# A hybrid attention layer on eight cores: later evacuations in ScalarE's queue, bias rows in long runs, gates moved forward

**Trace summary.** One profiled execution on the slowest core, in us unless ns is written; L12 is line 12 of the kernel. 1 busy time (PEld: TensorE's weight loads), 2 busy tenths in 40 slices (PEclk: granted clock), 3 DMA queues, 4 the chain that ended last, 5 costly groups with the idle time before them and its releaser, 6 DMA issues.

```text
span 4129.4 us, 55814 instructions; the slowest of 8 cores (4090.3 to 4129.4 us)
## 1 busy us (share of the span) xinstructions
PE 3747.8 (91%) x20740; PEld 1832.5 (44%) x20740; DVE 1803.5 (44%) x1813; ACT 1006.3 (24%) x1665; POOL 261.4 (6%) x297
## 2 busy tenths in 40 slices
PE   4888888697984999999998999999999999999996
PEld 3444545355451444444443444444444444444442
DVE  4667777587775333344442333333222322232232
ACT  5565565343442011122221111111001000000010
POOL 0000000000000111012210000000000000000000
PEclk9999999899996999999999999999999999999998
DMA  7344555799885444767779555656567455555565
GB/s 239 87 103 111 115 114 108 102 141 125 133 99 167 153 153 153 249 216 243 240 246 228 204 207 181 229 184 223 180 193 216 178 189 208 192 188 201 173 227 201
DMA packets 429658, 732.97 MB, mean 178 GB/s; under 512 B 332736, under 2 KB 333120, under 8 KB 359888
## 3 DMA queue, kind: packets, MB, share of 16 engines
q1 hardware_dynamic: 383216, 530.09, 43.4%
q0 software_dynamic: 27744, 163.66, 15.7%
q10 hardware_dynamic: 18432, 35.66, 2.8%
HBM read 567.77 MB, written 81.85 MB: 157 GB/s over the span
## 4 chain that ended last, share of the span: by engine, by line
PE 78%; DMA 9%; issue 4%; ACT 4%; DVE 4%; SPq 1%; POOL 0%; ACTq 0%; DVEq 0%; POOLq 0%
PE ps L78 78%; DMA WT<-W 3%; ACT kp L78 2%; DVE lg L78 2%; ACT W L78 1%; DMA out<-zf 1%; SPq L78 1%; DMA Llo<-Ls 1%; DMA mixs<-ost 1%; DMA OTh<-OTs 1%; DVE zf L78 0%; DMA wst<-wqkv_t 0%; DMA ffs<-ost 0%; DVE wbf L78 0%; DMA xs<-x 0%
## 5 line engine op out<-in xcount | busy, mean ns | idle before, releaser
L78 PE MATMUL ps<-u2T,wbf 128*128 128x512 bf16 x5632 | 1218.0, 379 | 9.5 <-DMA u2T<-u2s 9.5
L78 PE MATMUL ps<-uT,wbf 128*128 128x512 bf16 x4096 | 929.6, 382 | 0.0
L78 PEld LDWEIGHTS ps<-u2T,wbf 128*128 128x128 bf16 x5632 | 551.5, 98 | 675.7 <-issue 12.7
L78 DVE CAST wbf<-wst 128x2048 bf16<-128x2048 f32 x429 | 538.3, 1280 | 510.9 <-PE ps L78 415.5
L78 PEld LDWEIGHTS ps<-uT,wbf 128*128 128x128 bf16 x4096 | 398.0, 99 | 466.5 <-issue 14.9
L78 PE MATMUL ps<-wbf,aT 128*128 128x512 bf16 x2464 | 532.3, 379 | 3.1 <-DVE aT L78 2.2
L78 DVE TENSOR_TENSOR aT<-ps,sg 128x512 bf16<-128x512 f32 x176 | 121.5, 691 | 769.1 <-PE ps L78 769.1
L78 PE MATMUL ps<-kT,qT 128*128 128x512 bf16 (+3 forms) x640 | 187.1, 361 | 216.1 <-DVE lg L78 106.0
L78 PEld LDWEIGHTS ps<-wbf,aT 128*128 128x128 bf16 x2464 | 240.9, 98 | 294.6 <-issue 4.8
L78 DVE TENSOR_TENSOR_SCAN Pr<-kp 128x2047 bf16<-128x2047 f32 (+15 forms) x128 | 309.9, 2421 | 138.1 <-ACT kp L78 133.0
L78 ACT ACTIVATE sg<-ps 128x512 f32<-128x512 f32 x176 | 104.1, 597 | 969.7 <-PE ps L78 969.6
(11 more groups left out here) (82 smaller groups left out, 2107.6 us busy)
## 6 DMA issues: line engine op xcount, KB each, us to landing
wst<-wfg_t SPq DMA_DIRECT2D x88, 1024.0 KB, 7.5
wst<-wfu_t SPq DMA_DIRECT2D x88, 1024.0 KB, 5.3
wst<-wfd_t SPq DMA_DIRECT2D x88, 1024.0 KB, 5.2
wst<-wg_t SPq DMA_DIRECT2D x61, 1024.0 KB, 6.3
wst<-wqkv_t POOLq DMA_DIRECT2D x42, 1024.0 KB, 7.3
wst<-wo_t SPq DMA_DIRECT2D x32, 1024.0 KB, 7.8
wst<-wb_t SPq DMA_DIRECT2D x31, 1024.0 KB, 9.5
xs<-x SPq DMA_DIRECT2D x16, 1024.0 KB, 11.6
```

The lines of the kernel that those rows point to most:

```text
L78: ins = getattr(eng, meth)(**kw)
```

**Timings so far.**

- median of 3 runs: 4160.7 us (4138.52 to 4522.47)
- the profiled execution: 4130.97 us
- its span on the slowest core: 4129.4 us (cores from 4090.3)
- TensorE busy: 3747.8 us, 91%
- VectorE busy: 1803.5 us, 44%
- ScalarE busy: 1006.3 us, 24%
- TensorE's mean granted clock, slowest core: 0.968

**Computes.**

```python
u = rms_norm(x, g_pre)
q_sb, k_sb, v_sb, q_fx, k_fx, v_fx, f_logit, g_sb, g_fx = split(u @ w_in)
# branch A, 8 heads: stick-breaking attention
z = q_blk @ k.T * HEAD_DIM ** -0.5
w = sigmoid(z[t, s]) * prod_{s<j<t} (1 - sigmoid(z[t, j]))      # s < t
# branch B, 8 heads: softmax with a cumulative forget bias
cum = cumsum(log_sigmoid(f_logit + b_forget))
p = softmax(q_blk @ k.T * HEAD_DIM ** -0.5 + cum_q - cum_k)      # s <= t
merged = sigmoid(g_sb) * (o_sb @ w_branch_sb) + sigmoid(g_fx) * (o_fx @ w_branch_fox)
h = x + rms_norm(merged @ w_out, g_post)
out = h + rms_norm(swiglu(rms_norm(h, g_ffn_pre)), g_ffn_post)
```

**Patch.**

1. Evacuations of projections and of PV go through defer. In the attention loop they are put in a list evq with the step that made them. In the stick-breaking stage the list is worked off behind X_sb of the next step, in the forgetting stage ahead of X_fox; a group that takes a bank anew works off that bank's entry first (take_bank).
2. Ls is laid out head by head, so loadL reads one run of 1024 values where it read eight runs of 128. The columns of the forget logits, the bias tile and the constant that adds up the blocks follow that layout. The loads for the first two forgetting heads are issued in step 4 of the loop; their buffers are allocated ahead of kp.
3. weight(g) counts 300 units beside the columns, was 150. PV is emitted in groups of eight products, one group per step.
4. The first head's q, k and v buffers move to the top of SBUF. In head 15, after four empty items, the filler holds 12 halves of gate products for (c, j) = (0, 0), (0, 1), (1, 0) of the first half of positions; ScalarE copies them unactivated to tiles sg in the place of those buffers. Their weights and that of (1, 1) join the stream at head 14.
5. P5 runs the gates two column blocks ahead of the branches, with 12 gate tiles; the first P5 skips the three gates that are done and applies their sigmoid in place. The weight list `back` follows that order.

```diff
     G["OTs"] = nc.dram_tensor("OTs", [2 * NH, DH, S], BF16).ap()
-    G["Ls"] = nc.dram_tensor("Ls", [NB, NH, 128], F32).ap()
...
         return (q_, k_, v_)
 
+    m_q = al.mark()
+    al.top = al.LIMIT - 6 * S
     qkv = [mk_qkv(0)]
-    m_q = al.mark()
+    al.top = m_q
+    al.LIMIT -= 6 * S
...
-        calls = [("matmul", dict(out=bF[:, blk * 8:(blk + 1) * 8], lhsT=uTs(k, blk * 128, (blk + 1) * 128),
+        calls = [("matmul", dict(out=bF[:, blk:128:NB], lhsT=uTs(k, blk * 128, (blk + 1) * 128),
...
+    evq = []
+    clock = {"t": 0, "row": 0, "step": 0, "defer": False}
+
+    def run_evq(bank=None, before=1 << 30):
+        for it in list(evq):
+            if it[2] < before and (bank is None or it[0] == bank):
+                evq.remove(it)
+                it[1]()
+
+    def take_bank(i):
+        run_evq(bank=i)
+        return banks[i]
+
+    def defer(bank, fn):
+        if clock["defer"]:
+            evq.append((bank, fn, clock["step"]))
+        else:
+            fn()
...
                     if a == 0:
-                        st_["b"] = pb[cnt["p"] % 2]
+                        st_["i"] = cnt["p"] % 2
+                        st_["b"] = take_bank(st_["i"])
                         cnt["p"] += 1
...
                     if a == 1:
-                        kb.op(ACT, "activation", dict(out=dst.t[:, tc * 512:(tc + 1) * 512], in_=bt[:, :],
-                                                      func=AF.Copy, scale=sc), writes=[br_, dst.r])
+                        defer(st_["i"], lambda: kb.op(ACT, "activation", dict(
+                            out=dst.t[:, tc * 512:(tc + 1) * 512], in_=bt[:, :], func=AF.Copy, scale=sc),
+                            writes=[br_, dst.r]))
...
+    fx = {"Lhi": Slot(kb, "Lhi", [128, 1024], F32, dma=True),
+          "Llo": [Slot(kb, f"Llo{i}", [128, 1024], F32, dma=True) for i in range(2)]}
...
-        fx["Lhi"] = Slot(kb, "Lhi", [128, 1024], F32, dma=True)
-        fx["Llo"] = [Slot(kb, f"Llo{i}", [128, 1024], F32, dma=True) for i in range(2)]
-        fx["hi"] = -1
-        fx["lo"] = -1
 
     def loadL(h, part):
         if h >= NH:
             return
         sl = fx["Lhi"] if part else fx["Llo"][h % 2]
-        src = Ls[8 * part:8 * part + 8, h:h + 1, :].rearrange("b h t -> h b t").broadcast_to([128, 8, 128])
-        kb.dma(POOL, sl.ds, sl.t[:, :].rearrange("p (b t) -> p b t", b=8), src, reads=[L_res], writes=[sl.r])
+        src = Ls[h:h + 1, 8 * part:8 * part + 8, :].rearrange("h b t -> h (b t)").broadcast_to([128, 1024])
+        kb.dma(POOL, sl.ds, sl.t[:, :], src, reads=[L_res], writes=[sl.r])
...
-        while pvq and any(p[2] is WTr[e][r] for p in pvq):
+        while any(p[2] == e for p in pvq):
             pvq.pop(0)[1]()
...
         if r == 0:
-            for rr in range(4):
-                pvq.append((clock["t"] + LAG, (lambda: PV(hx, c)) if rr == 3 else (lambda: None), WTr[e][rr]))
-
-    def PV(hx, c):
+            st_ = {}
+            for b0 in range(0, 4 * c + 4, 8):
+                pvq.append((clock["t"] + LAG, lambda b0=b0: PV(hx, c, b0, st_), e, hx))
+
+    def PV(hx, c, b0, st_):
         e = c % 2
         V = qkv[hx % 2][2]
-        bO, rO = banks[6 + cnt["o"] % 2]
         n = 4 * c + 4
+        if b0 == 0:
+            st_["i"] = 6 + cnt["o"] % 2
+            st_["o"] = Ost[cnt["o"] % 2]
+            cnt["o"] += 1
+            st_["b"] = take_bank(st_["i"])
...
+                      for b in range(b0, min(b0 + 8, n))], reads=[V.r] + WTr[e], writes=[rO])
+        if b0 + 8 >= n:
+            ost = st_["o"]
+
+            def ev():
+                kb.op(ACT, "activation", dict(out=ost.t[:, :], in_=bO[:, :], func=AF.Copy), writes=[rO, ost.r])
+                kb.dma(POOL, ost.ds, OTs[hx, :, c * 512:(c + 1) * 512], ost.t[:, :], reads=[ost.r], writes=[OT_res[hx][c]])
+            defer(st_["i"], ev)
...
-        return b - a + 150
+        return b - a + 300
...
+    def pre_gates():
+        while any(p[3] < 2 * NH - 1 for p in pvq):
+            pvq.pop(0)[1]()
...
+        for s_ in qkv[0]:
+            al.kill(s_.r)
+        for i in range(6):
+            sgT.append(Slot(kb, f"sg{i}", [128, 512], F32))
...
+                def f(tc=tc, a=a):
+                    if not sgT:
+                        pre_gates()
+                    if tc == 0 and a == 0:
+                        st_["w"] = ws.use()
+                    w = st_["w"]
+                    if a == 0:
+                        st_["i"] = cnt["p"] % 2
+                        st_["b"] = take_bank(st_["i"])
+                        cnt["p"] += 1
+                    bt, br_ = st_["b"]
...
+                    if a == 1:
+                        sg = sgT[2 * gi + tc]
+                        defer(st_["i"], lambda: kb.op(ACT, "activation", dict(out=sg.t[:, :], in_=bt[:, :], func=AF.Copy),
+                                                      writes=[br_, sg.r]))
+                out_.append(f)
+        return out_
...
             items = k_ + q_ + v_
+        else:
+            items = [lambda: None] * 4 + sum([gate_pre_items(gi) for gi in range(3)], [])
         if hx == 0:
             items[2:2] = gits
-        if hx == 2 * NH - 1:
-            for n_ in range(4):
-                c, j = divmod(n_, 3)
-                ws.add((wg_t[c], wg_t[KC + c], wb_t[c])[j], wbf[n_])
-            ws.pump()
-        return Filler(items, 24 * 150 + 17408)
+        if hx == 2 * NH - 2:
+            for n_, (c, j) in enumerate(gseq + [(1, 1)]):
+                ws.add(wg_t[c + j * KC], wbf[n_])
+        return Filler(items, 24 * 300 + 17408)
 
     filler = new_filler(0)
     filler.burst(1)
     Zp(0)
     Zp(1)
+    clock["defer"] = True
     for g in range(G_):
         hx = pieces[g][0]
+        clock["step"] = g
...
+        if g == 4:
             loadL(0, 1)
             loadL(0, 0)
             loadL(1, 0)
         if hx < NH:
             X_sb(g)
+            run_evq(before=g)
         else:
+            run_evq(before=g)
             X_fox(g)
...
             if pieces[g + 2][0] != pieces[g + 1][0]:
                 filler.flush()
+                run_evq()
                 filler = new_filler(pieces[g + 2][0])
...
         clock["t"] += weight(g)
-        while pvq and pvq[0][0] <= clock["t"]:
+        if pvq and pvq[0][0] <= clock["t"]:
             pvq.pop(0)[1]()
+    filler.flush()
     for f_ in late:
         f_()
     while pvq:
         pvq.pop(0)[1]()
+    run_evq()
+    clock["defer"] = False
...
-        for c in range(KC):
-            back += [wg_t[c], wg_t[KC + c], wb_t[c]]
+        for c in range(KC + 2):
+            back += [wg_t[c + j * KC] for j in range(2) if c < KC] + ([wb_t[c - 2]] if c >= 2 else [])
...
+        sv = al.top
+        al.top = al.LIMIT - 12 * 2048
+        sg = list(pre)
+        low = [Slot(kb, f"sg{6 + i}", [128, 512], F32) for i in range(6)]
+        if not sg:
+            sg = [Slot(kb, f"sg{i}", [128, 512], F32) for i in range(6)]
+        sg += low
+        al.top = sv
...
-        for c in range(KC):
-            for j in range(2):
-                w = ws.use()
...
-                    tsl = (t0 + tc * 512, t0 + (tc + 1) * 512)
...
+        for s_ in pre:
+            kb.op(ACT, "activation", dict(out=s_.t[:, :], in_=s_.t[:, :], func=AF.Sigmoid), writes=[s_.r])
+
+        def tile(c, j, tc):
+            return sg[(4 * c + 2 * j + tc) % 12]
+
+        def gate(c, j):
...
+        def branch(c):
...
                     bt, br_ = banks[4 + 2 * j + tc]
+                    s_ = tile(c, j, tc)
                     kb.group(PE, [("matmul", dict(out=bt[:, :], lhsT=w.t[:, j * NH + k, :],
...
+
+        for c in range(KC + 2):
+            for j in range(2):
+                if c < KC and not (pre and (c, j) in gseq):
+                    gate(c, j)
+            if c >= 2:
+                branch(c - 2)
...
-    P5(0, merged, OTh, nofill)
+    P5(0, merged, OTh, nofill, sgT)
...
-    before = (j % 8 == s % 8) & (j // 8 < s // 8)
+    before = (j // NB == s // NB) & (j % NB < s % NB)
```

More of the change, by code:

```diff
@@ L504, in g1_ @@
                                              op0=ALU.add), reads=[za.r, mx.r], writes=[cumL.r])
-            kb.dma(POOL, cumL.ds, Ls.rearrange("b h t -> (b h) t"), cumL.t[:, :], reads=[cumL.r], writes=[L_res])
+            kb.dma(POOL, cumL.ds, Ls.rearrange("h b t -> (h b) t"), cumL.t[:, :], reads=[cumL.r], writes=[L_res])
         return g0, [g1_]
@@ L653, in _emit @@
     late = []
-    clock = {"t": 0, "row": 0}
     LAG = 5000
@@ L685, in turn @@
         if r == 0:
-            for rr in range(4):
-                pvq.append((clock["t"] + LAG, (lambda: PV(hx, c)) if rr == 3 else (lambda: None), WTr[e][rr]))
-    def PV(hx, c):
+            st_ = {}
+            for b0 in range(0, 4 * c + 4, 8):
+                pvq.append((clock["t"] + LAG, lambda b0=b0: PV(hx, c, b0, st_), e, hx))
+    def PV(hx, c, b0, st_):
         e = c % 2
         V = qkv[hx % 2][2]
-        bO, rO = banks[6 + cnt["o"] % 2]
         n = 4 * c + 4
```

(46 more changed lines are left out.)

36 lines of the change are left out of this document (20 added, 16 removed).

**Predicted.** Attention bound by no full engine but by waits at joints, TensorE filling the time from 1673 us on; terms 63 + 26 + 40 + 7 + 25 = 161 off 4130.97 give 3970, plus 10: 3980 us (3915 to 4065).

**After the run.** The kernel now needs 5.4% less time.

The changed kernel is faster: its time is 0.946 of before (95% interval 0.932 to 0.959) and, measured again, 0.948 (0.941 to 0.956). Its runs took 3905.95 to 3947.88 us and, the second time, 3912.69 to 3935.56, with 3918.24 for the profiled execution; before has 4138.52 to 4160.7 and 4119.43 to 4147.45.

What follows compares the result with a forecast made beforehand.

Steps and rivals of the forecast that it cites:

- A: Stick-breaking stage: evacuations one step later cut TensorE's 103 us wait for W; 63 us (10 to 103), 67 a head.
- B: Before the forgetting stage: bias loads issued at step 4 end VectorE's waits for Lhi and Llo; 26 us (20 to 29).
- C: Forgetting stage: bias rows in 4 KB runs instead of eight of 512 B land in about 4 us; 40 us (0 to 61).
- E: Merge: gates two columns in front fill TensorE's wait for OTh; 25 us (15 to 28).
- I leave 40 of the 103: Stick-breaking stage: 40 of TensorE's 103 us wait for W stay, as two engines so near each other never mesh fully.
- the cast would just not wait: Early bias loads on POOL's queue: if slow, three take about 50 us, when the next weight's cast is due; no cost.
- the first rival: Forgetting stage: bias load stays slow through many partitions reading one address; C gives 0, time 4020; chance 0.22.
- Part D: Around the last head: earlier weight stream removes the 13.31 us stall, gates use TensorE's idle; net 7 us (0 to 13).
- I take off 3: Merge: 3 us off the 28 us of gate products, for weight loads sharing the transfers with OTh.
- The scans: Stick-breaking stage rival: scans set the pace through two kp buffers, heads near 74, A gives 10, time 4033; chance 0.15.
- The projection bank: Rival: PSUM bank held about 2 us longer makes TensorE wait; gain gone at 0.9 us each, 4232 at 1.4; chance 0.04.
- The small one: Attention: output matmuls due too early, before their transposes; TensorE waits some 2 us a head, 30 in all.

Runs made afterwards that it cites:

- x_deferonly: The kernel before plus the later evacuations alone: stick-breaking stretch 506.5 us (before 612.6), forgetting stretch 489.5, as before.
- x_two: The kernel before plus the later evacuations and the new bias layout, nothing else: stretches 495.2 and 428.1 us, span 3929.3.
- x_late: The changed kernel with the first three bias loads back at the change of branch, new layout kept: stick-breaking and forgetting stretches 501.4 and 416.9 us.
- x_pitch: The changed kernel with bias rows in eight runs of 512 B, 640 B apart: stick-breaking and forgetting stretches 491.0 and 415.0 us.
- x_after_again: The changed kernel itself, unedited, profiled a second time as base of comparison: 3918.24 us.
- x_short: The changed kernel with the old bias layout (eight 512 B runs, 4096 B apart), early loads kept: stick-breaking and forgetting stretches 530.3 and 479.5 us.
- x_nopre: The changed kernel without gate products beside the last head: last head 62.8 us, merge's first half 339.7 (changed kernel 64.0 and 340.4).
- x_othfirst2: The changed kernel with the first merge's weight loads from column 3 on held until OTh is complete, pump ahead dropped: 3894.9 us, 0.942 of before.
- x_w150: The changed kernel with the old filler weights, 150 for 300: stretches 487.0 and 412.9 us, span 3902.4.

**Why the forecast was right, and where not.**

The forecast was 3980 (3915 to 4065), faster. Of the six runs behind the times above three lie inside, at its low end, and three 0.5 to 9 us below it; 161 us were summed, about 200 came between the two profiles. That this is inside at all is partly luck: A, B and C brought more than their terms, and had E not fallen 21 us short, most of the runs would lie below the range. C's gain came although its cause was named wrongly, since the new layout changed the right thing along with the wrong one. By its steps:

**Part A, 63 us: mechanism right, mis-sized.** Measured 81 to 106. The failed term is "I leave 40 of the 103", argued from two engines near to each other that never mesh: 2.8 us were left, and heads 1 to 6 run at 59.4 to 64 us (median 60.6), not 67. TensorE's 62.4 a head without its wait, taken as a floor, was too high as well: it is busy 464 us of eight heads, 58 each, 94% of the stage. VectorE's 58.6 was the better floor.

**Parts B and C, 26 + 40: 20 us short, cause of C wrong.** The layout brings 73 us (x_deferonly to x_two) and the early issue 13 (x_late), 86 for 66. In the forgetting stretch the layout brings 61.4, which was the bound of C and not its value; of this, 9 are the wait for Llo that B had counted (10.4 in x_deferonly, 1.1 in x_two). The load takes 5.3 and 6.7 us where C took 4. C's reason, "runs of 4 KB instead of eight of 512 B", is refuted by x_pitch: the prediction compared a load with a store, which differ in direction, in repeated reading and in the distance of the runs as well as in their length, and named the length. So is the first rival, many partitions reading one address. The rule set against the change, the Trainium skill's "DMA: Bandwidth & Descriptors", section Specifications (512 B is enough for line rate), agrees with x_pitch: on core 7 an Lhi load in 512 B runs lands in 5.6 us, and in one run of 4 KB (x_after_again) in 5.9. Its consequence, no gain, didn't follow, since the old layout was slow for another reason. The same page of the Trainium skill, section "Latency and other measured facts", has copies whose rate falls as the pitch from partition to partition goes from 512 KiB to 2 and 4 MiB, and says that 4 KiB of padding restored it at 4 MiB and 192 B did not. That is another pattern: here the 4 KB lie between the runs of one partition, and 128 partitions read the same runs; no run here shows whether the two have one cause. B's argument that slow early loads would cost nothing ("the cast would just not wait") left out the transposes: x_short pays some 40 us in head 0. Its first stretch is 24 us longer than that of x_deferonly, which has the same layout and late loads, and its second 10 shorter: in the old layout the early issue gains nothing.

**Part D, 7 us: right in sum.** The cast's hole is gone (the forgetting head before the last one takes 70 us in x_two and 58 in the changed kernel) and the last head is 1.6 longer: about 10. The gates themselves bring nothing as the change stands (x_nopre).

**Part E, 25 us: wrong.** 16.3 came and 12.4 were given back. Two steps failed. "I take off 3" for weight loads that share the transfers should have been 10: OTh is complete 47 us after attention, not 37, and x_othfirst2, which holds these loads back, gets 20 us back. With 28 less 10 the first half's 16.3 is nearly reached. "In the second half the reorder moves nothing": it looked at TensorE's waits for OTh alone, and not at what the 14 us of gates between two blocks had been covering on VectorE. The opening remark that the change reorders nothing behind 1673 us that TensorE waits for fails with it, since the second half stands there. The 4.66 us there is in the trace; that the longer waits in the output products (18.2 for 10.0) come from the same backlog is argued, not tested; kernels with the old merge order have 575 to 579 us there, those with the new 584 to 590.

**Rivals.** The scans don't set the pace: x_deferonly's heads 1 to 6 take 59 to 61 us. The projection bank never became a wait of TensorE. The small one came as told, output products due too early, with 14.7 us in the stick-breaking stage for "30 in all"; it is one of the two signs of being wrong that came, the other is OTh landing much later than 37 us after attention. The filler's weight costed at nothing was worth nothing (x_w150).

**To carry to other kernels.**

When an engine's queue mixes work that is ready with work that isn't, put the unready operation one step later; the gain is bounded by the busiest engine, not by a guess at how well engines mesh. When a transfer is slow, vary its length and its stride apart before naming the cause. When products are moved in front of a wait, ask what arrives at the wait's end and who shares its transfers: work done earlier pays only if the arrival isn't moved later, and work taken from between two groups uncovers what it hid.

**What the runs showed of the chip.**

A 512 KB load that gives all 128 partitions the same eight 512 B runs lands in 14.9 (Lhi) and 19.6 us (Llo) with the runs 4096 B apart and in 5.6 and 9.0 with 640 B, with the same bytes and run length (x_short, x_pitch, core 7, medians of eight loads). While the slow form runs on POOL's queue, DMA transposes on SP's queue are held back (one lands after 50.4 us, and ScalarE stands 39.23). Its cost differed by core: x_short's forgetting stretch is 428 us on core 5 and 493 on core 2; in x_after_again and x_pitch, with fast loads, all eight cores show 415. Loads on different queues slow each other: four 1 MB loads of OTh land in 22.6 us with ten 1 MB weight loads issued beside them, and in 14.6 with three (x_after_again, x_othfirst2, core 5, medians).
